# Projections of the mixing stage in pairs of units: 512 output columns by half of the input rows

## What was changed

The twelve units become six pairs. A pair covers 512 output columns; its first unit holds the upper four chunks of the input rows, its second the lower four. The token tiles of a pair go to two neighbouring banks, (0, 1) or (6, 7) in turn. ScalarE evicts both banks after the second unit. The transposes start after unit 8 instead of 7, in groups of 4, 6, 4 and 3 instead of 4, 4, 4, 4 and 1. The sums of the modulation halves move from bank 7 to bank 0, with a wait ahead of unit 8. The host lays the weights out to match. `deep` existed before:

```diff
--- before.py
+++ after.py
@@ -70,7 +70,7 @@
 T_SCALED = {0, 1, 2, 6, 7, 11, 12, 13}
 NTB = len(T_COLS)
 QKV_ORDER = [11] + list(range(11))
-TURNS_AT = {7: (0, 4), 8: (4, 8), 9: (8, 12), 10: (12, 16), 11: (16, 17)}
+TURNS_AT = {8: (0, 4), 9: (4, 10), 10: (10, 14), 11: (14, 17)}
 
 
 B1_UNITS = 12
@@ -1912,7 +1912,7 @@
 
 
         N2 = Norm("n2", 3)
-        names = {"q_out": 12, "rope2": 1, "fox_abs": 1, "fox_ln": 1, "fox_log": 1, "cum_mm": 1, "cum_out": 1, "cum_turned": 1,
+        names = {"q_out": 6, "rope2": 1, "fox_abs": 1, "fox_ln": 1, "fox_log": 1, "cum_mm": 1, "cum_out": 1, "cum_turned": 1,
                  "fox_rows": 1, "tb_mm": 17, "tb_act": 9, "tb_dve": 8, "cb_made": 1, "cb_hi": 1, "cb_lo": 1, 
                  "hid_made": 1, "ck_mm": 1, "ck_out": 1, "cs_mm": 1, "cs_sub": 1, "zeroed": 1, "hid_turned": 1, "hid_act": 1, "oc_out": 1, "sig_done": 3, "y_half": 1, "cs_exp": 1, "cs_done": 1, "cp_mm": 1,
                  "cp_out": 1, "oc_mm": 1, "s2_mm": 20, "negmax2": 20, "exp2": 20, "p2_turned": 20, "pt2_out": 20, "pv2": 20,
@@ -1950,7 +1950,7 @@
         FF0, QK0 = LAYER0, LAYER0 + FFN_UNITS
         CM0 = QK0 + 15
         BR0 = QK0 + 26
-        QB = (0, 1, 6)
+        QB = ((0, 1), (6, 7))
         CG = [QK0 + 12 + f + (2 if f >= 3 else 0) for f in range(12)]
         WO0, FF1 = BR0 + 3, QK0 + MIX_UNITS
 
@@ -1986,11 +1986,22 @@
                 pe.wait_ge(*N1.x_new.at(3))
                 keep_busy(9, 7)
             hidden_pe(pe, FF0, E0, l * (2 * FFN_GROUPS) + MOE_N, FFN_HALVES[l, 0], 0, l, lambda: norm_pe(pe, N2, 1, l, 0, xn, TB))
+            def project2(j, t, lo_at=None):
+
+                wh, wl = (w.rearrange("p (k n) -> p k n", k=4) for w in unit(pe, QK0 + j, E0))
+                for k in range(4):
+                    kk = 4 * (j % 2) + k
+                    if lo_at and (t, kk) in lo_at:
+                        pe.wait_ge(*lo_at[t, kk])
+                    ins = mm3(PS[:, QB[j // 2 % 2][t]], hhi[:, kk, t * P:(t + 1) * P], hlo[:, kk, t * P:(t + 1) * P],
+                              wh[:, k], wl[:, k], kk == 0, kk == DC - 1)
+                return ins
+
             for t in range(NT):
                 for j in range(3):
                     if t == 0 and j == 2:
                         norm_pe(pe, N2, 1, l, 1, xn, TB)
-                    ins = project(unit(pe, QK0 + j, E0), hhi, hlo, QB[j], (t,), None if j else lo_at(1, l))
+                    ins = project2(j, t, None if j == 2 else lo_at(1, l))
                     if t:
                         ins.then_inc(unit_used, 1)
                     if t + j == 0:
@@ -2006,15 +2017,21 @@
                     ins.then_inc(*B["tb_mm"].up)
 
             for j in range(3, 12):
-                pe.wait_ge(*B["q_out"].at(j - 3, l))
-                project(unit(pe, QK0 + j, E0), hhi, hlo, QB[j % 3]).then_inc(unit_used, 1)
+                if j % 2 == 0 and j >= 4:
+                    pe.wait_ge(*B["q_out"].at(j // 2 - 2, l))
+                    if l == 0 and j == 8:
+                        pe.wait_ge(*ada_out.at(QKV_HALVES[0] - PE_HALVES))
+                for t in range(NT):
+                    ins = project2(j, t)
+                ins.then_inc(unit_used, 1)
                 if l == 0 and j in (6, 10):
-                    half_sum(pe, QKV_HALVES[j // 10], 7)
-                if j == 7:
+                    pe.wait_ge(*B["q_out"].at(j // 2 - 1, l))
+                    half_sum(pe, QKV_HALVES[j // 10], 0)
+                if j == 8:
                     pe.wait_ge(*B["rope2"].at(0, l))
                     pe.wait_ge(*N2.row.at(1, l))
                 if j in TURNS_AT:
-                    pe.wait_ge(*B["q_out"].at(j - 1, l))
+                    pe.wait_ge(*B["q_out"].at(j // 2 - 1, l))
                     turn_blocks(*TURNS_AT[j])
 
             def gate_unit(f, bank, tile=None):
@@ -2043,7 +2060,7 @@
             for t in range(NT):
                 ins = nc.tensor.transpose(PS[:, 3, (1 + t) * P:(2 + t) * P], ct[:, t], ident)
             ins.then_inc(*B["cum_turned"].up)
-            pe.wait_ge(*B["q_out"].at(11, l))
+            pe.wait_ge(*B["q_out"].at(5, l))
             gate_unit(2, 6)
 
             if l == 0:
@@ -2225,10 +2242,16 @@
             for j in range(12):
                 if j == 3:
                     gate_act(act, N2, 1, l, 2)
-                u = QKV_ORDER[j]
                 act.wait_ge(unit_used, E0 * 3 + (QK0 + j + 1))
-                nc.scalar.activation(qj[:, :, u * 256:u * 256 + 256], PS[:, QB[j % 3]].rearrange("p (t n) -> p t n", t=2),
-                                     ACT.Copy).then_inc(*B["q_out"].up)
+                if j % 2:
+                    b = QB[j // 2 % 2][0]
+                    if j == 1:
+                        nc.scalar.activation(qj[:, :, 2816:3072], PS[:, b:b + 2, 0:256], ACT.Copy)
+                        ins = nc.scalar.activation(qj[:, :, 0:256], PS[:, b:b + 2, 256:512], ACT.Copy)
+                    else:
+                        o = 512 * (j // 2) - 256
+                        ins = nc.scalar.activation(qj[:, :, o:o + 512], PS[:, b:b + 2], ACT.Copy)
+                    ins.then_inc(*B["q_out"].up)
                 conv_hi(act, QK0 + j + RING, E0)
                 if j == 3:
                     act.wait_ge(*B["fox_abs"].at(0, l))
@@ -2389,7 +2412,7 @@
 
             def rotate():
 
-                dve.wait_ge(*B["q_out"].at(5, l))
+                dve.wait_ge(*B["q_out"].at(2, l))
                 x = qj[:, :, 0:N_ROT * HD].rearrange("p t (h r) -> p t h r", r=HD)
                 c, s_ = (k1[:, K1[n]].rearrange("p (t n) -> p t n", t=2).unsqueeze(2).to_broadcast([P, 2, N_ROT, 8])
                          for n in ("cos2", "sin2"))
@@ -2406,14 +2429,14 @@
                     rotate()
                 if l == 0 and 1 <= j <= 8:
                     v, n = QKV_HALVES[(j - 1) // 4], 2 * ((j - 1) % 4)
-                    if n == 6 and v > QKV_HALVES[0]:
-                        half_out(dve, v - 1, 7)
+                    if n == 4 and v > QKV_HALVES[0]:
+                        half_out(dve, v - 1, 0)
                     half_step(dve, v, n)
                     half_step(dve, v, n + 1)
                 if j in TURNS_AT:
                     turned_out(*TURNS_AT[j])
             if l == 0:
-                half_out(dve, QKV_HALVES[1], 7)
+                half_out(dve, QKV_HALVES[1], 0)
             dve.wait_ge(*B["zeroed"].at(0, l))
             dve.wait_ge(*B["tb_act"].at(0, l))
             cb3 = cb.rearrange("p (t n) -> p t n", n=32)
@@ -2838,7 +2861,7 @@
         w1 = a["nsa_cmp_w1_2"][l].reshape(2, 32, 64, 128).transpose(0, 2, 1, 3).reshape(P, 32 * 128)
         branches = np.concatenate([a["br_w_nsa_2"][l], a["br_w_dil_2"][l], a["br_w_fox_2"][l]])
         gates = list(wide(m[:, fq + 1158:]))
-        seq += ffn[0] + [wide(qkv)[u] for u in QKV_ORDER] + gates[:3] + [w1[:, :UNIT], w1[:, UNIT:]] + gates[3:]
+        seq += ffn[0] + [u for p in range(6) for u in deep(qkv[:, np.r_[2816:3072, 0:2816][512 * p:512 * p + 512]])] + gates[:3] + [w1[:, :UNIT], w1[:, UNIT:]] + gates[3:]
         seq += list(tall(branches)) + list(tall(a["mix_w_out_2"][l])) + ffn[1]
     seq += [np.zeros((P, UNIT), np.float32)] * RING
     assert len(seq) == N_UNITS
```

## What the kernel has to compute

```python
SEQ, D_MODEL, DEPTH_2 = 256, 1024, 2
IN_WIDTHS = (NSA_Q_W, NSA_KV_W, NSA_GATE_W, 3 * DIL_W, 3 * FOX_W, FOX_HEADS, 3 * D_MODEL)
...
    p = h @ w_in                    # h: 256 x 1024, normalised and modulated
    q, kv, gates, dil, fox, f, m = _split_cols(p, IN_WIDTHS)
    # rotary embedding, then three kinds of attention on q, k, v;
    # their outputs are projected, multiplied by sigmoid(m), summed and projected again
```

## Where the time went without the edit

| What | Value |
|---|---|
| time of the profiled execution, its span | 1996.17 us, 1994.4 us |
| TensorE (PE) busy | 1921.5 us, 96% |
| VectorE (DVE), ScalarE (ACT) busy | 1381.7 us (69%), 990.9 us (50%) |
| projection stage of the second of the two layers, 1544 to 1606 us: PE busy | 62.00 of 62.00 us, clock 1.00 |
| granted PE clock over 1050 to 1056 us | 0.72 |
| 128x256 matmul of this form, mean of one | 286 to 293 ns |
| 128x1024 copy of the row factor by ScalarE | 1.02 us |

### Profiler output for the unedited kernel

The page is one execution under the profiler, slowest core; times in us unless marked ns, Lnnn a source line. Parts: engine busy times, 40 slices in busy tenths (PEclk is TensorE's granted clock), DMA queues, the critical chain, the costliest instruction groups (busy, mean ns, idle before and its releaser), DMA issues.

```text
span 1994.4 us, 30127 instructions
## 1 busy us (share of the span) xinstructions
PE 1921.5 (96%) x12742; PEld 1718.9 (86%) x12773; DVE 1381.7 (69%) x1475; ACT 990.9 (50%) x1153; POOL 92.5 (5%) x117
## 2 busy tenths in 40 slices
PE   7989999999999999999998999999999999999997
PEld 3977778888887999899997899989998999879997
DVE  4889668898897777776445787778776563475444
ACT  3356457777775433454554433343334544544432
POOL 0330100000001000000000000000002000000000
PEclk9989989999999999999999999999999999999999
DMA  9555549999994787574322487648774552135554
GB/s 370 197 226 200 192 163 350 348 375 346 349 373 186 292 301 285 190 274 158 140 85 106 191 337 287 262 175 338 293 278 162 190 190 85 64 127 186 180 184 159
DMA packets 63878, 458.43 MB, mean 230 GB/s; under 512 B 7040, under 2 KB 7296, under 8 KB 8832
## 3 DMA queue, kind: packets, MB, share of 16 engines
q1 hardware_dynamic: 63744, 456.51, 60.7%
HBM read 455.43 MB, written 1.05 MB: 229 GB/s over the span
## 4 chain that ended last, share of the span: by engine, by line
PE 59%; issue 23%; DVE 10%; ACT 4%; DMA 1%; DVEq 1%; POOL 1%; POOLq 0%; SPq 0%; ACTq 0%
PE PS L359 17%; PE PS L361 16%; PE PS L360 16%; DVE acc L332 3%; DVE wlo L286 3%; ACT whi L280 2%; PE PS L345 1%; PE PS L972 1%; DMA ada<-in_ada 1%; PE PS L1339 1%; PE PS L1265 1%; PE PS L1351 1%; PE PS L2100 1%; PE PS L2125 1%; POOL Z L491 0%
## 5 line engine op out<-in xcount | busy, mean ns | idle before, releaser
L286 DVE TENSOR_TENSOR wlo<-raw,whi 128x2048 fp32r<-128x2048 f32 x282 | 646.2, 2294 | 324.2 <-ACT whi L280 318.9
L280 ACT ACTIVATE whi<-raw 128x2048 fp32r<-128x2048 f32 x282 | 538.4, 1912 | 349.5 <-PE PS L361 304.3
L359 PE MATMUL PS<-whi,hhi 128*128 128x256 f32 (+1 forms) x1568 | 503.1, 321 | 15.3 <-DVE wlo L286 7.1
L361 PE MATMUL PS<-whi,hlo 128*128 128x256 f32 (+1 forms) x1568 | 491.4, 313 | 0.0
L360 PE MATMUL PS<-wlo,hhi 128*128 128x256 f32 (+1 forms) x1568 | 491.2, 313 | 0.0
L359 PEld LDWEIGHTS PS<-whi,hhi 128*128 128x128 f32 x1568 | 302.7, 193 | 41.0 <-issue 11.1
L359 PE MATMUL PS<-hhi,whi 128*128 128x256 f32 x1152 | 327.0, 284 | 2.7 <-DVE mod L354 2.7
L361 PE MATMUL PS<-hhi,wlo 128*128 128x256 f32 x1152 | 326.0, 283 | 0.0
L360 PE MATMUL PS<-hlo,whi 128*128 128x256 f32 x1152 | 326.0, 283 | 0.0
L361 PEld LDWEIGHTS PS<-whi,hlo 128*128 128x128 f32 x1568 | 302.2, 193 | 16.9
L360 PEld LDWEIGHTS PS<-wlo,hhi 128*128 128x128 f32 x1568 | 302.7, 193 | 15.4
(11 more groups left out here) (412 smaller groups left out, 1813.3 us busy)
## 6 DMA issues: line engine op xcount, KB each, us to landing
raw<-in_stream SPq DMA_DIRECT2D x285, 1024.0 KB, 4.9
ada<-in_ada SPq DMA_DIRECT2D x92, 1024.0 KB, 4.8
ada<-in_stream SPq DMA_DIRECT2D x48, 1024.0 KB, 5.0
raw<-in_ada SPq DMA_DIRECT2D x3, 1024.0 KB, 15.9
xs<-in_x SPq DMA_DIRECT2D x1, 1024.0 KB, 12.0
Z<-in_ada SPq DMA_DIRECT2D x1, 1024.0 KB, 19.9
Z<-in_ctx SPq DMA_DIRECT2D x1, 1024.0 KB, 12.1
masks<-in_masks SPq DMA_DIRECT2D x2, 512.0 KB, 9.9
```

The costliest lines, as they stand in the source:

```text
L280: nc.scalar.activation(whi[:, s], src, ACT.Copy).then_inc(hi_ready, 1)
L286: nc.vector.tensor_tensor(wlo[:, s], src, whi[:, s].bitcast(F32), ALU.subtract).then_inc(lo_ready, 1)
L359: nc.tensor.matmul(out_, ah, bh, start=start, stop=False, skip_group_check=check)
L361: return nc.tensor.matmul(out_, al, bh, start=False, stop=stop, skip_group_check=check)
```

## Timing with the edit

Slower: a run takes 1.0% more time than it did.

The changed kernel takes 2016.39 us (median of four runs, 2015.65 to 2017.77). The ratio to the kernel before is 1.0103, with a 95% interval of 1.0086 to 1.0121. The profiled execution has a span of 2016.0 us against 1994.4.

A forecast was written before the change was run, and what follows sets the result against it. The prediction took TensorE to bound the stage: waits of 21.2 us less a 6.6 us gain give net +14.6, and slower clock adds 5.1, so 1996.3 + 14.6 + 5.1 = 2016 us, range 2008 to 2022.

The forecast's parts named there:

- The gain of the pair form: Query, key and value projections: half as many matmuls, 5.47 us a unit instead of 5.76, saving 6.6 us over both layers.
- Block 5 behind unit 9: Transposes after unit 9: the last of six needs VectorE's copy of block 5; TensorE waits 5.2 us more in each layer.
- Block 14 behind unit 11: Transpose after unit 11: ScalarE copies block 14 behind the conversion, by 3.1 us instead of 0.45, costing 2.65 us per layer.
- The sum of the modulation half: First layer: unit 8 waits for the shift sum, which VectorE reads only after converting behind unit 7, costing 5.5 us.
- The clock: TensorE after three of the new waits: clock 0.72 over the next 6 us, about 1.7 us lost each, 5.1 us added.

## Review

### Why the prediction came out right, and which step missed

The change made the kernel slower by 20 us, 1.03% (0.86 to 1.21%). The main cause is the new grouping of the transposes. It makes TensorE wait six times in two layers for copies that ScalarE and VectorE make behind a weight conversion; a seventh wait is for a sum that VectorE reads behind such a conversion, and behind most of the waits TensorE runs at half clock. With the old grouping put back and the pairs kept, the two stages took 187.5 us instead of 211.1 and the kernel 1993.58 us where the kernel before took 1993.0. With the sum read one unit earlier as well, it took 1987.25 us: the pair form itself gains, and the schedule put around it loses.

- **The gain of the pair form, 6.6 us.** The prediction took, in each of 24 units, 24 matmuls at 0.228 us (5.47 us) instead of 5.76 us, and 0.4 us off the total for the first units. Measured with all the new waits taken out, the two stages took 180.5 us instead of 186.9, a gain of 6.4 us.
- **Block 5 behind unit 9, 5.2 us in each layer.** Six blocks are transposed in a row on four banks, and the last needs VectorE's copy of block 5. The prediction said that TensorE resumes 6.04 us after ScalarE's eviction begins instead of 0.9. It resumed at 6.09 us in both layers (922.87 less 916.78 us in the first). The profile divides this into two waits, for the copies of blocks 4 and 5: 4.6 us of idle time in the first layer, 4.8 in the second. The estimate of 0.44 us more for two banks was good: the conversion now starts 0.92 us after the eviction does, where it was 0.49 us. The old units with nothing but the new grouping took 2011.9 us against 1993.0: the loss from the transposes belongs to the grouping, which asks a bank for its second block in the same group, while the first still waits to be copied.
- **Block 14 behind unit 11, 2.65 us in each layer.** Its bank is wanted at once by the next product, and ScalarE copies it only behind a conversion. The wait measured 2.53 us in both.
- **The sum of the modulation half, 5.5 us in the first layer.** The product of unit 8 waits until VectorE has read the sum from its bank. The prediction gave the 5.5 us without its working; the wait measured 5.36 us. Reading the sum one unit earlier removed it and shortened the first stage by 7.9 us, which includes the slow matmuls behind it.
- **The clock, 5.1 us: the step that missed.** The prediction priced three slow stretches at 1.7 us each and gave the two waits for block 14 no such price, without a reason. There were five slow stretches, and with the waits filled by matmuls of zeros the stages became 10.0 us shorter. The waits of 2.53 us cost the clock as well, about 1.6 us each (behind the one in the first layer 16 matmuls of 256 columns took 3.52 us instead of 1.92). Each of the three longer stretches cost 2.1 to 2.4 us rather than 1.7: unit 8 of the first layer took 8.00 us behind its wait, and 5.60 with the wait filled. The 1.7 us came from a stretch before the change that was slow for 3.7 us; these were slow for 4.6 to 5.2 us.

So the sum for the stages should have been the seven waits, 19.9 us by the profile, less 6.4, plus 10.0, which is 23.5 us; the stages did grow by 24.2 us. The prediction had 19.7 us for them (21.2 and 5.1, less 6.6), which is 4.5 too few. That its 2016 us met 2016.39 so closely is luck. Of the 4.5 us, 1.4 go with the profiled execution of the changed kernel, which lay that far above the median of its four runs, and 2.6 were set off outside the stages, where its profiled execution was shorter than that of the kernel before: 0.7 us ahead of the first stage, 0.3 us between the stages, and 1.6 us behind the second, where the kernel before had a stretch of small matmuls at a clock of 0.85 over 20 us and the changed kernel had 0.91. In seven profiled kernels whose differences all lie in these stages the time outside them ran from 1802.6 to 1807.5 us, so these 2.6 us tell nothing of the change. What sets the place of the slow stretch behind the second stage was not tried.

On the clock the Trainium skill, page "TensorE: Matmul & The Clock Gate", Part 1, gives starts of 512-column matmuls 426.7 ns apart at 1.2 GHz. The trace agrees: the slow ones stand 0.43 us apart, at a granted clock of 0.50.

### What to carry to other kernels

When the producers of a stage are merged into larger units, look next at every ring of banks around it: a group of transposes should be no longer than the ring, because the next block needs a copy that stands behind whatever the copying engines do at the group's start. The same holds for whoever takes a bank of the last group next, as the product behind unit 11 did here. Put a small read that TensorE needs a unit earlier in the other engine's order, so that it does not stand behind a long conversion at the moment when TensorE asks; here that was one number in one line, and worth 7 to 8 us in its stage. Price an idle stretch of TensorE at its own length and the slow clock behind it, which here added half as much again (10.0 us on waits of about 20).

### What the runs showed of the hardware

Doubling the columns of a matmul saves a constant for each matmul left out: 256 columns take 0.120 us at full clock and 512 take 0.228, so about 12 ns of each are no columns. The matmuls of zeros, in bf16 and with the same stationary operand each time, were 0.216 us apart at the same 512 columns (23 of them in 5.13 us, the last of 0.38 us, so 22 steps in 4.75 us). The fp32r matmuls of this kernel, which change the stationary operand each time, thus took 0.012 us more; which of the two differences is behind it was not tried.

The clock does not always fall at once, and equal waits do not always cost the same. Behind a wait of 2.53 us in the second layer of the changed kernel, TensorE resumed at full speed and fell to half only in its fifth matmul, as its timeline shows (0.28 us, then 0.34, then 0.42):

```profile
1627.04 0.39 PE L359 MATMUL PS<-whi,hhi 128*128 128x256 f32 x1 [2.53 <-ACT Z L2240]
1627.26 0.28 PE L360 MATMUL PS<-wlo,hhi 128*128 128x256 f32 x1
...
1627.61 0.34 PE L360 MATMUL PS<-wlo,hhi 128*128 128x256 f32 x1
1627.75 0.42 PE L361 MATMUL PS<-whi,hlo 128*128 128x256 f32 x1
```

With the old units and the new grouping, a wait of 2.10 us was followed by 48 matmuls at full clock in the first layer, and in the second by ten at full clock and then about 16 at half clock (granted clock 0.50 from 1623.3 to 1626.4 us). So the first matmuls behind a wait do not tell whether the clock was kept.
